# Attention scores as two 320-column halves in two PSUM banks, with the low-part pass as two 64-row products

## The chip, the cores and the metric

The kernel runs on one core of a Trainium2 chip. The metric is the time of one execution on the device in microseconds; lower is better. Of a core's engines these matter here: TensorE (PE in the profile, and PEld for its weight loads), VectorE (DVE), ScalarE (ACT), GpSimd (POOL) and SyncE (SP), the last two of which issue most of the DMAs.

## The reference

The reference is one layer of a diffusion backbone over 512 latent tokens and 128 prompt tokens: a projection, two kinds of attention, a gated merge, and a mixture of 16 experts. The change is in the attention scores. Kind A has 8 heads with two softmax maps each, kind B has 16 query heads on 4 key heads; the head size is 64 in both. A latent query sees 512 latent keys and 128 context keys, a prompt query only the 128 prompt keys.

```python
def diff_attention(q, k, v, lam, lambda_init, subln_g):
    scale = A_HEAD_DIM ** -0.5
    def block(qb):
        s = jnp.einsum('bqhnd,bkhnd->bhnqk', qb, k).astype(jnp.float32) * scale
        p = jax.nn.softmax(s, axis=-1)
        a = p[:, :, 0] - lam * p[:, :, 1]
        o = jnp.einsum('bhqk,bkhe->bqhe', a.astype(v.dtype), v)
        ...

def gqa_attention(q, k, v):
    ...
        qg = qb.reshape(b, nq, B_KV_HEADS, n_rep, B_HEAD_DIM)
        s = jnp.einsum('bqhgd,bkhd->bhgqk', qg, k).astype(jnp.float32) * scale
        p = jax.nn.softmax(s, axis=-1)
        o = jnp.einsum('bhgqk,bkhd->bqhgd', p.astype(v.dtype), v)
        ...
```

## The kernel before

Every number that TensorE multiplies in its fast 32-bit form (F32R in the code) is split into a high part and a low rest, and a product is made of passes over these parts. The kernel runs in stages: projection (units of one 128-token tile and one 512-column block, 24 products each; L1770 to L1772), attention, output branches, and experts. Each engine has its program written out by hand, and semaphores order them; there is no scheduler, so what an engine does next is the next line of its own loop.

The projection turns queries and keys so that the head dimension lies on partitions. The turned tiles wait in a ring of three staging tiles (`tst`), and GpSimd stores them to DRAM (`store_turned`, L2166) in two DMAs, one for even and one for odd heads: `q_scr` and `k_scr` hold, for each pair of parts, 64 rows of high parts and 64 rows of low parts.

Attention goes by bundles: eight of kind A (one head, two maps, five query tiles of which the last is the prompt's) and four of kind B (one key head, four query heads, five tiles each). Queries (`qtb`), keys (`ktb`) and values (`vb`) have two buffers each, chosen by the bundle's number. GpSimd loads the first bundle, SP the others: `load_qk` for a bundle waits until the scores of the bundle before the last are done (`s_ready`), `load_v` until its products with v are done. In `qtb` the 128 partitions are 64 high and 64 low parts of the queries. In `ktb` group 0 holds the keys' high parts on partitions 0 to 63 and again on 64 to 127, group 1 the low parts likewise; four DMAs of 64 partitions fill it. So a product of the 128 query rows with group 0 gives (high + low query) times high key, and one with group 1 adds (high + low query) times low key.

On PE, the loop over steps makes the scores of a map (`scores`, L1872), then turns p of an earlier job (`turn_p`, L1883), then multiplies with v for a still earlier one (`times_v`, L1900 in kind A, L1898 in kind B, there as 64-column products in the two halves of the array). A map's scores lie in one pair of PSUM banks, 640 columns in a row: 512 in the first bank and 128 in the second, with one pair for even and one for odd maps; so a map waits until the exponential of the map before the last (`e_done`) is done. VectorE takes the maximum of the row (L1366), ScalarE the exponential and its sum (L992), VectorE then the difference of two maps or the division, and ScalarE copies the turned p out of PSUM (L974). For a prompt tile a map is two products of 128 columns.

Elsewhere on PE, L1799 and L1800 make a modulation row: two 128-row products with 2 columns of weights, then two 12-row products.

Of the kernel before, what the change touches and what calls it, by code (L numbers as in the profile page):

```python
# [109 lines left out]
def hybrid_step(nc, t):  # L110

    with ExitStack() as ctx:
# [14 lines left out]
        k_scr = dram("k_transposed", (2, (MAPS_A + B_KV) // 2, P, KCOL))  # L127
# [26 lines left out]
        s7.close()  # L154
        w_parts = [sb("w_parts0", [P, 2, NC_CH, 2, CW], F32R)]
# [142 lines left out]
        for i in sorted(tst_no):  # L298
            for j in tst_no[i]:
                count[j % TST] += 32  # L300
                tst_sum[j] = count[j % TST]
# [141 lines left out]

        def group_bank(g):
            return (pair[2][:, 0:CW], pair[2][:, CW:], pair[3][:, 0:CW])[g % 3]
# [3 lines left out]
        def width(j):  # L449
            return P if jobs[j][3] == PROMPT else NKEY  # L450

        def load_qk(eng, bi, done):
# [8 lines left out]
            src = k_scr[h % 2:h % 2 + 1, MAPS_A // 2 + h // 2] if kind else k_scr[:, h]  # L461
            for g in range(2):
                for part in range(2):
                    eng.dma_start(ktb[s][HD * part:HD * part + HD, 0:nk, g].bitcast(F32),
                                  src[:, HD * g:HD * g + HD].rearrange("m p q -> p m q")).then_inc(done, 16)
# [378 lines left out]
        def _(act):  # L844
# [139 lines left out]
            for j in range(N_STEP):  # L984
                if j < NJ:
                    for m in [m for m in range(jobs[j][4], NM) if maps[m][0] == j]:
# [4 lines left out]
                        w = width(j)  # L991
                        act.activation(pbuf[:, m % PR, 0:w], spair(m)[:, 0:w], ACT.Exp, bias=nmax[:, m % RR:m % RR + 1],  # L992
# [139 lines left out]
        def _(dve):  # L1132
# [227 lines left out]
            for j in range(N_STEP):  # L1360
                if j < NJ:
                    for m in [m for m in range(jobs[j][4], NM) if maps[m][0] == j]:
# [3 lines left out]
                        dve.tensor_reduce(nmax[:, m % RR:m % RR + 1], spair(m)[:, 0:width(j)], AX.X, ALU.max,  # L1366
# [367 lines left out]
        def _(pe):  # L1734
# [125 lines left out]
            def scores(m):  # L1860
# [6 lines left out]
                q = qtb[s][:, r if kind else n, tt * P:(tt + 1) * P]  # L1867
                k = ktb[s][:, 0 if kind else n]
                runs = [(NKEY, 0, P)] if tt == PROMPT else [(0, 0, CW), (CW, CW, P)]
                for g in range(2):  # L1870
                    for k0, c0, w in runs:
                        last = pe.matmul(spair(m)[:, c0:c0 + w], q, k[:, g, k0:k0 + w], start=g == 0, stop=g == 1)  # L1872
# [246 lines left out]
        def _(pool):  # L2119
# [33 lines left out]
            def store_turned(i):  # L2153
# [11 lines left out]
                for half in range(2):  # L2165
                    pool.dma_start(place[half, p0:p0 + np_, :, col:col + P].rearrange("m (h d) q -> d (m h) q", h=2),  # L2166
                                   tst[HD * half:HD * half + HD, j % TST, 0:np_].rearrange(
                                       "d m h q -> d (m h) q").bitcast(F32)).then_inc(st, 16)
# [207 lines left out]
```

## Time and profile before

| | us |
|---|---|
| median of 3 runs | 1344.34 |
| lowest and highest run | 1342.39, 1352.52 |
| span of the profiled execution, first to last instruction | 1348.0 |
| from the first to the last score product, by the profile | 447.87 to 708.90 |

The profile shows one execution. Its time is known by its span; what lies around the span is not listed apart. Times of rows count from the span's start. PE's rows are products, PEld's the weight loads; a product's listed length holds the time until its result has landed, so the pace of products is read from their starts.

### The profile page before, as it was taken

How to read it: one execution, taken by the hardware profiler on the slowest of the kernel's cores; microseconds unless marked ns; L12 is line 12 of the kernel's file. 1: busy time of each engine (PE TensorE's matmuls, PEld its weight loads, DVE VectorE, ACT ScalarE, POOL GpSimd, SP SyncE). 2: the span in 40 equal slices, each digit the busy share in tenths (PEclk: the TensorE clock that was granted, in tenths of full speed). 3: DMA queues.
4: the chain of work that ended last, by engine and by line, in shares of the span. 5: the costliest groups of instructions: out<-in, count | busy, mean ns of one | idle time of the engine just before them, and what ended most of it. 6: DMA issues, size and time to landing. Idle time of an engine off the chain costs nothing.

```text
span 1348.0 us, 20612 instructions
## 1 busy us (share of the span) xinstructions
PE 1261.2 (94%) x6743; PEld 1010.6 (75%) x6743; DVE 951.3 (71%) x1720; ACT 660.3 (49%) x1051; POOL 215.6 (16%) x313
## 2 busy tenths in 40 slices
PE   7999999999999899999898999995799999999994
PEld 4777777777888788888786778784688888888862
DVE  5765531748471587878886544688899999999956
ACT  1522222222322477777673412223478788788833
POOL 0023221020222000011111000100131212112211
PEclk9899999999999899999999999996799999999997
DMA  9977665462546878634103534545899999999955
GB/s 348 295 251 236 211 225 180 154 222 86 185 131 199 201 179 197 197 105 131 48 19 90 172 110 155 200 157 211 318 375 377 363 389 386 385 386 373 381 193 113
DMA packets 150340, 301.07 MB, mean 223 GB/s; under 512 B 20381, under 2 KB 31197, under 8 KB 150265
## 3 DMA queue, kind: packets, MB, share of 16 engines
q1 hardware_dynamic: 122424, 232.72, 50.5%
q0 software_dynamic: 21920, 62.13, 14.7%
q10 hardware_dynamic: 5920, 5.24, 1.3%
q8 instruction: 44, 0.72, 0.2%
q14 instruction: 32, 0.25, 0.1%
HBM read 258.71 MB, written 53.38 MB: 232 GB/s over the span
## 4 chain that ended last, share of the span: by engine, by line
PE 79%; DVE 9%; DMA 6%; issue 2%; SPq 2%; ACT 1%; POOL 1%; DVEq 0%; ACTq 0%; POOLq 0%
PE psum_pair L1770 8%; PE psum_pair L1772 8%; PE psum_pair L1771 8%; PE psum_pair L2056 5%; PE psum_pair L2057 5%; PE psum_pair L1872 5%; PE psum_pair L2058 5%; PE psum_pair L1939 4%; PE psum_pair L1941 3%; PE psum_pair L1940 3%; PE psum_pair L1898 3%; PE psum_pair L1883 3%; DMA k_bundle<-k_transposed 3%; PE psum_pair L2072 3%; PE psum_pair L2071 3%; PE psum_pair L2073 3%
## 5 line engine op out<-in xcount | busy, mean ns | idle before, releaser
L1770 PE MATMUL psum_pair<-w_parts,h_hi 128*128 128x512 f32 x520 | 207.4, 399 | 3.0 <-DVE h_lo L1288 3.0
L1772 PE MATMUL psum_pair<-w_parts,h_lo 128*128 128x512 f32 x520 | 203.7, 392 | 0.0
L1771 PE MATMUL psum_pair<-w_parts,h_hi 128*128 128x512 f32 x520 | 203.3, 391 | 0.0
L1138 DVE TENSOR_TENSOR w_parts<-w_raw,w_parts 128x1024 fp32r<-128x1024 f32 x72 | 83.3, 1219 | 92.9 <-ACT w_parts L852 92.3
L992 ACT ACTIVATE p_unnormed<-psum_pair,minus_max 128x640 f32<-128x640 f32 (+1 forms) x160 | 113.4, 711 | 69.3 <-DVE minus_max L1366 67.9
L1872 PE MATMUL psum_pair<-k_bundle,q_bundle 128*128 128x512 f32 (+1 forms) x576 | 125.1, 346 | 14.0 <-ACT p_unnormed L992 9.6
L1366 DVE TENSOR_REDUCE minus_max<-psum_pair 128x1 f32<-128x640 f32 (+1 forms) x160 | 111.9, 715 | 33.6 <-PE psum_pair L1872 31.2
L1770 PEld LDWEIGHTS psum_pair<-w_parts,h_hi 128*128 128x128 f32 x520 | 98.2, 189 | 30.8 <-issue 11.6
L1872 PEld LDWEIGHTS psum_pair<-k_bundle,q_bundle 128*128 128x128 f32 x576 | 89.8, 197 | 34.9 <-issue 20.8
L1772 PEld LDWEIGHTS psum_pair<-w_parts,h_lo 128*128 128x128 f32 x520 | 98.0, 188 | 21.1
L1771 PEld LDWEIGHTS psum_pair<-w_parts,h_hi 128*128 128x128 f32 x520 | 98.3, 189 | 19.4
L1624 DVE TENSOR_TENSOR w_parts<-w_raw_b,w_parts 128x1024 fp32r<-128x1024 f32 x76 | 88.0, 1220 | 5.1 <-ACT w_parts L1056 5.1
L1624 DVE TENSOR_TENSOR w_lo_c<-w_raw_c,w_hi_c 128x1024 fp32r<-128x1024 f32 x76 | 88.5, 1219 | 1.5 <-ACT w_hi_c L1056 1.2
L1624 DVE TENSOR_TENSOR w_parts<-w_raw,w_parts 128x1024 fp32r<-128x1024 f32 x76 | 87.9, 1217 | 0.3 <-issue 0.3
L852 ACT CAST w_parts<-w_raw 128x1024 fp32r<-128x1024 f32 x72 | 70.3, 1049 | 30.2 <-PE psum_pair L1941 22.3
L1056 ACT CAST w_hi_c<-w_raw_c 128x1024 fp32r<-128x1024 f32 x76 | 74.9, 1051 | 5.1 <-DMA w_raw_c<-in_w_gate_up 4.2
L1056 ACT CAST w_parts<-w_raw 128x1024 fp32r<-128x1024 f32 x76 | 74.0, 1047 | 0.2 <-issue 0.2
L1056 ACT CAST w_parts<-w_raw_b 128x1024 fp32r<-128x1024 f32 x76 | 73.9, 1052 | 0.0
L974 ACT COPY p_turned<-psum_pair 128x512 f32<-128x512 f32 x126 | 71.2, 589 | 0.8 <-PE psum_pair L1883 0.8
L1939 PE MATMUL psum_pair<-w_parts,oA_turned_hi 128*128 128x512 f32 x160 | 64.8, 405 | 4.3 <-issue 2.7
L2056 PE MATMUL psum_pair<-w_parts,expert_in_hi 128*128 128x512 f32 x160 | 64.6, 404 | 1.0 <-DVE expert_in_lo L1629 1.0
L2057 PE MATMUL psum_pair<-w_parts,expert_in_hi 128*128 128x512 f32 x160 | 64.3, 402 | 0.0
(361 smaller groups left out, 2611.4 us busy)
## 6 DMA issues: line engine op xcount, KB each, us to landing
w_raw<-in_w_gate_up SPq DMA_DIRECT2D x76, 512.0 KB, 10.4
w_raw_c<-in_w_gate_up SPq DMA_DIRECT2D x72, 512.0 KB, 10.6
w_raw_b<-in_w_down SPq DMA_DIRECT2D x72, 512.0 KB, 10.0
w_raw<-in_w_in SPq DMA_DIRECT2D x52, 512.0 KB, 8.7
ada_raw<-in_w_ada SPq DMA_DIRECT2D x32, 512.0 KB, 7.6
k_bundle<-k_transposed SPq DMA_DIRECT2D x28, 384.0 KB, 8.7
q_transposed<-turned_staging POOLq DMA_DIRECT2D x40, 256.0 KB, 6.5
ada_raw_early<-in_w_ada SPq DMA_DIRECT2D x16, 512.0 KB, 8.7
```

Source lines behind the costliest of these rows:

```text
L992: act.activation(pbuf[:, m % PR, 0:w], spair(m)[:, 0:w], ACT.Exp, bias=nmax[:, m % RR:m % RR + 1], accum_out=rsum[:, m % RR:m % RR + 1]).t ...
L1056: act.copy(expert_hi(place, c), landing(place, c)).then_inc(hi_done, 1)
L1138: dve.tensor_tensor(w_parts[b % 2][:, 1, c], w_raw[:, c], w_parts[b % 2][:, 0, c].bitcast(F32), ALU.subtract).then_inc(lo_done, 1)
L1366: dve.tensor_reduce(nmax[:, m % RR:m % RR + 1], spair(m)[:, 0:width(j)], AX.X, ALU.max, negate=True).then_inc(nb_done, 1)
L1624: dve.tensor_tensor(expert_lo(place, c), landing(place, c), expert_hi(place, c).bitcast(F32), ALU.subtract).then_inc(lo_done, 1)
L1770: pe.matmul(out, a_hi, hi, start=kk == 0, stop=False)
L1771: pe.matmul(out, a_hi, lo, start=False, stop=False)
L1772: return pe.matmul(out, a_lo, hi, start=False, stop=kk == KD - 1)
L1872: last = pe.matmul(spair(m)[:, c0:c0 + w], q, k[:, g, k0:k0 + w], start=g == 0, stop=g == 1)
L1939: pe.matmul(out, a_hi[:, kk], hi, start=kk == 0, stop=False)
L2056: pe.matmul(out, xt_hi[:, kk], hi, start=kk == 0, stop=False)
L2057: pe.matmul(out, xt_hi[:, kk], lo, start=False, stop=False)
```

## The change

A latent map's 640 keys become two halves of 320, one in each bank of the pair, each from the bank's start. The first pass is two products over 128 rows: the query's high and low parts with the key's high part (`k[:, 0]`). The second pass is two products over 64 rows each: the query's high part with the key's low part, for the first half on partitions 0 to 63 and for the second on 64 to 127. The product of the two low parts is left out. For the second half the query's high part must lie on partitions 64 to 127 too: SP loads it once more, for kind A into the unused half of `qtb`, for kind B into a new buffer `qhb` in the place of an idle weight buffer. A prompt map is one product over 128 rows and one over 64.

`k_scr` now holds each part twice, in the layout of `ktb`, so that a bundle's keys are loaded by two DMAs over 128 partitions; GpSimd stores each key tile with four DMAs in place of two. Maximum and exponential read the map as two runs of 320 (`score_parts`); p itself lies as before.

```diff
-        k_scr = dram("k_transposed", (2, (MAPS_A + B_KV) // 2, P, KCOL))
+        k_scr = dram("k_transposed", (2, (MAPS_A + B_KV) // 2, 2, P, KCOL))
...
+        qhb = [sb(f"q_high_again{i}", [P, REP, NT * P], F32R, s3q) for i in range(2)]
...
-                count[j % TST] += 32
+                count[j % TST] += 32 if units[i][0] in ("q", "bq") else 64
...
+        KH = NKEY // 2
+
+        def score_parts(m, tile):
+
+            if tile == PROMPT:
+                return spair(m)[:, 0:P]
+            return spair(m)[:].rearrange("p (b c) -> p b c", b=2)[:, :, 0:KH]
...
             for half in range(2):
                 eng.dma_start(qtb[s][:, half:nq:2].bitcast(F32),
                               q_scr[half, pq:pq + nq // 2].rearrange("m p q -> p m q")).then_inc(done, 16)
-            src = k_scr[h % 2:h % 2 + 1, MAPS_A // 2 + h // 2] if kind else k_scr[:, h]
-            for g in range(2):
-                for part in range(2):
-                    eng.dma_start(ktb[s][HD * part:HD * part + HD, 0:nk, g].bitcast(F32),
-                                  src[:, HD * g:HD * g + HD].rearrange("m p q -> p m q")).then_inc(done, 16)
+                if kind:
+                    again = qhb[s][HD:, half:nq:2]
+                else:
+                    again = qtb[s][HD:, nq + half:2 * nq:2]
+                eng.dma_start(again.bitcast(F32), q_scr[half, pq:pq + nq // 2, 0:HD].rearrange("m p q -> p m q")).then_inc(done, 16)
+            for i in range(2):
+                if kind:
+                    eng.dma_start(ktb[s][:, 0, i].bitcast(F32), k_scr[h % 2, MAPS_A // 2 + h // 2, i]).then_inc(done, 16)
+                else:
+                    eng.dma_start(ktb[s][:, i].bitcast(F32), k_scr[i, h].rearrange("g p q -> p g q")).then_inc(done, 16)
...
-                        w = width(j)
-                        act.activation(pbuf[:, m % PR, 0:w], spair(m)[:, 0:w], ACT.Exp, bias=nmax[:, m % RR:m % RR + 1],
+                        tile = jobs[j][3]
+                        act.activation(unnormed_parts(m, tile), score_parts(m, tile), ACT.Exp, bias=nmax[:, m % RR:m % RR + 1],
...
-                        dve.tensor_reduce(nmax[:, m % RR:m % RR + 1], spair(m)[:, 0:width(j)], AX.X, ALU.max,
+                        dve.tensor_reduce(nmax[:, m % RR:m % RR + 1], score_parts(m, jobs[j][3]), AX.X if jobs[j][3] == PROMPT else AX.XY, ALU.max,
...
-                q = qtb[s][:, r if kind else n, tt * P:(tt + 1) * P]
+                cols = slice(tt * P, (tt + 1) * P)
+                q = qtb[s][:, r if kind else n, cols]
+                again = qhb[s][HD:, r, cols] if kind else qtb[s][HD:, 2 + n, cols]
                 k = ktb[s][:, 0 if kind else n]
-                runs = [(NKEY, 0, P)] if tt == PROMPT else [(0, 0, CW), (CW, CW, P)]
-                for g in range(2):
-                    for k0, c0, w in runs:
-                        last = pe.matmul(spair(m)[:, c0:c0 + w], q, k[:, g, k0:k0 + w], start=g == 0, stop=g == 1)
+                runs = [(NKEY, 0, P, q[0:HD], 0)] if tt == PROMPT else [(0, 0, KH, q[0:HD], 0), (KH, CW, KH, again, HD)]
+                for k0, c0, w, _, _ in runs:
+                    pe.matmul(spair(m)[:, c0:c0 + w], q, k[:, 0, k0:k0 + w], start=True, stop=False)
+                for k0, c0, w, high, p0 in runs:
+                    last = pe.matmul(spair(m)[:, c0:c0 + w], high, k[p0:p0 + HD, 1, k0:k0 + w], start=False, stop=True)
...
+                    for copy in range(2):
+                        pool.dma_start(k_scr[half, p0:p0 + np_, :, HD * copy:HD * copy + HD, col:col + P].rearrange(
+                            "m g d q -> d (m g) q"), src).then_inc(st, 16)
```

PE's order before, in a bundle of kind B: the last turn of one job, the product with v (ten products of 64 columns of v), the scores of a latent map, and the turns of the next job.

```order
L1883 MATMUL psum_pair<-identity,p_unnormed 128x128
L1898 MATMUL psum_pair<-p_turned,v_bundle 64x128 x10
L1872 MATMUL psum_pair<-k_bundle,q_bundle 128x512
L1872 MATMUL psum_pair<-k_bundle,q_bundle 128x128
L1872 MATMUL psum_pair<-k_bundle,q_bundle 128x512
L1872 MATMUL psum_pair<-k_bundle,q_bundle 128x128
L1883 MATMUL psum_pair<-identity,p_unnormed 128x128 x5
```

PE's order after, at the same place; the last two score products are the 64-row ones.

```order
L1908 MATMUL psum_pair<-identity,p_unnormed 128x128
L1923 MATMUL psum_pair<-p_turned,v_bundle 64x128 x10
L1895 MATMUL psum_pair<-k_bundle,q_bundle 128x320 x2
L1897 MATMUL psum_pair<-k_bundle,q_bundle 128x320
L1897 MATMUL psum_pair<-k_bundle,q_high_again 128x320
L1908 MATMUL psum_pair<-identity,p_unnormed 128x128 x5
```

The four products of a map stay four, at the same place among the others; their rows, columns and banks are what changes.

SP's order before, between two bundles of kind A: the values' last load, then queries, keys and values of the next bundle.

```order
L472 DMA v_bundle<-in_cache_a_v 128x128
L459 DMA q_bundle<-q_transposed 128x640 x2
L464 DMA k_bundle<-k_transposed 64x2x768 x4
L471 DMA v_bundle<-values_a 128x5x128
L472 DMA v_bundle<-in_cache_a_v 128x128
```

SP's order after, at the same place.

```order
L494 DMA v_bundle<-in_cache_a_v 128x128
L476 DMA q_bundle<-q_transposed 128x640
L482 DMA q_bundle<-q_transposed 64x640
L476 DMA q_bundle<-q_transposed 128x640
L482 DMA q_bundle<-q_transposed 64x640
L487 DMA k_bundle<-k_transposed 128x2x768 x2
L493 DMA v_bundle<-values_a 128x5x128
```

The keys' four DMAs of 64 partitions became two of 128, behind two more of 64 partitions for the queries' high parts; the values still come last.

## Rows read from the trace of the kernel before

**Rows 1.** The page, sections 1 and 2.
```profile
PE 1261.2 (94%) x6743; PEld 1010.6 (75%) x6743; DVE 951.3 (71%) x1720; ACT 660.3 (49%) x1051; POOL 215.6 (16%) x313
...
GB/s 348 295 251 236 211 225 180 154 222 86 185 131 199 201 179 197 197 105 131 48 19 90 172 110 155 200 157 211 318 375 377 363 389 386 385 386 373 381 193 113
```

**Rows 2.** Attention's parts: us, busy PE, PEld, DVE, ACT, POOL, PE clock, DMA share, GB/s.
```profile
447.87:565.38 117.51, 107.67 (x744) 96.24 (x745) 96.15 (x198) 86.84 (x233) 5.70 (x7) 0.96 0.76 194
565.38:708.90 143.52, 136.42 (x1268) 114.82 (x1268) 117.60 (x289) 104.76 (x251) 21.15 (x38) 0.99 0.28 82
```

**Rows 3.** Timeline of PE, a step of part A.
```profile
start us, us, engine line op out<-in xcount [idle before <-releaser]
476.93 1.57 PE L1872 MATMUL psum_pair<-k_bundle,q_bundle 128*128 128x512 f32 x8
478.33 0.71 PE L1883 MATMUL psum_pair<-identity,p_difference 128*128 128x128 f32 x5
478.88 1.28 PE L1900 MATMUL psum_pair<-v_bundle,p_turned 128*128 128x128 f32 x10
479.92 1.56 PE L1872 MATMUL psum_pair<-k_bundle,q_bundle 128*128 128x512 f32 x8
```

**Rows 4.** Timeline of SP and PE at the fourth bundle.
```profile
478.32 0.91 SPq L459 DMA_DIRECT2D q_bundle<-q_transposed  x2
479.27 3.46 SPq L464 DMA_DIRECT2D k_bundle<-k_transposed  x4
...
489.50 0.41 PE L1872 MATMUL psum_pair<-k_bundle,q_bundle 128*128 128x128 f32 x2 [0.24 <-ACT p_unnormed L992]
...
491.81 1.60 PE L1872 MATMUL psum_pair<-k_bundle,q_bundle 128*128 128x512 f32 x8 [0.62 <-DMA k_bundle<-k_transposed]
```

**Rows 5.** Timeline of PE, starts of the second and ninth bundle.
```profile
463.18 1.58 PE L1872 MATMUL psum_pair<-k_bundle,q_bundle 128*128 128x512 f32 x8 [0.38 <-DMA k_bundle<-k_transposed]
...
565.38 0.87 PE L1872 MATMUL psum_pair<-k_bundle,q_bundle 128*128 128x512 f32 x4
```

**Rows 6.** Timeline of PE in part B.
```profile
605.51 1.31 PE L1898 MATMUL psum_pair<-p_turned,v_bundle 128*64 128x128 f32 x20
606.75 0.91 PE L1872 MATMUL psum_pair<-k_bundle,q_bundle 128*128 128x512 f32 x4
...
608.86 0.71 PE L1883 MATMUL psum_pair<-identity,p_unnormed 128*128 128x128 f32 x5
609.50 0.77 PE L1898 MATMUL psum_pair<-p_turned,v_bundle 128*64 128x128 f32 x10
```

**Rows 7.** Timeline of PE, products of the projection.
```profile
442.26 0.39 PE L1770 MATMUL psum_pair<-w_parts,h_hi 128*128 128x512 f32 x1
442.49 0.39 PE L1771 MATMUL psum_pair<-w_parts,h_hi 128*128 128x512 f32 x1
```

**Rows 8.** Timeline of PE's weight loads (PEld), a prompt map.
```profile
600.38 0.30 PEld L1872 LDWEIGHTS psum_pair<-k_bundle,q_bundle 128*128 128x128 f32 x2 [0.17 <-issue]
...
600.62 0.62 PEld L1883 LDWEIGHTS psum_pair<-identity,p_unnormed 128*128 128x128 f32 x5
```

**Rows 9.** Timeline around the 12-row L1800, and its idle by line.
```profile
108.48 1.02 PE L1799 MATMUL psum_pair<-mod_parts,pick_cols 128*2 128x512 f32 x2 [0.98 <-DVE turned_staging L1226]
...
108.90 0.59 PE L1799 MATMUL psum_pair<-mod_parts,pick_cols 128*2 128x512 f32 x1
...
109.42 0.08 PEld L1800 LDWEIGHTS psum_pair<-ada_bias,pick_rows 12*2 12x2 f32 x2 [0.86 <-issue]
...
  issue: 6.9, 8
```

**Rows 10.** Timeline of PE's weight loads after a product with v.
```profile
606.75 0.53 PEld L1872 LDWEIGHTS psum_pair<-k_bundle,q_bundle 128*128 128x128 f32 x3 [0.17 <-issue]
```

**Rows 11.** Timeline of GpSimd, a key tile's store.
```profile
137.71 1.39 POOL L2166 DMA_DIRECT2D k_transposed<-turned_staging  x2 [4.53 <-DVE turned_staging L1226]
```

**Rows 12.** DMA issues of part A: line, KB each, us to landing.
```profile
v_bundle<-in_cache_a_v SPq DMA_DIRECT2D x6, 64.0 KB, 2.9
```

More of the change, by code:

```diff
@@ L154, in hybrid_step @@
         s7.close()
+        s3q = ExitStack()
+        qhb = [sb(f"q_high_again{i}", [P, REP, NT * P], F32R, s3q) for i in range(2)]
+        s3q.close()
         w_parts = [sb("w_parts0", [P, 2, NC_CH, 2, CW], F32R)]
@@ L442, in spair, with unnormed_parts @@
             return pair[m % 2]
+        KH = NKEY // 2
[3 more added lines that the diff above has]
+            return spair(m)[:].rearrange("p (b c) -> p b c", b=2)[:, :, 0:KH]
+        def unnormed_parts(m, tile):
+            if tile == PROMPT:
+                return pbuf[:, m % PR, 0:P]
+            return pbuf[:, m % PR].rearrange("p (b c) -> p b c", b=2)
         def group_bank(g):
@@ L2165, in store_turned @@
                 for half in range(2):
-                    pool.dma_start(place[half, p0:p0 + np_, :, col:col + P].rearrange("m (h d) q -> d (m h) q", h=2),
-                                   tst[HD * half:HD * half + HD, j % TST, 0:np_].rearrange(
-                                       "d m h q -> d (m h) q").bitcast(F32)).then_inc(st, 16)
+                    src = tst[HD * half:HD * half + HD, j % TST, 0:np_].rearrange("d m h q -> d (m h) q").bitcast(F32)
+                    if place is q_scr:
+                        pool.dma_start(q_scr[half, p0:p0 + np_, :, col:col + P].rearrange("m (h d) q -> d (m h) q", h=2),
+                                       src).then_inc(st, 16)
+                        continue
+                    for copy in range(2):
+                        pool.dma_start(k_scr[half, p0:p0 + np_, :, HD * copy:HD * copy + HD, col:col + P].rearrange(
+                            "m g d q -> d (m g) q"), src).then_inc(st, 16)
             def after(i):
```

## The prediction

> **What bounds the kernel now.** I read the page first: TensorE (PE) is busy for 94% of the span [rows 1]. That is an average, so I cut out the stage that the change touches, attention, from its first score product (447.87) to its last (708.90), and looked at its two parts apart [rows 2]: the differential part (A, eight bundles, 117.5 us) and the grouped-query part (B, four bundles, 143.5 us). In both PE is busiest, with 107.7 and 136.4; VectorE follows with 96.2 and 117.6. DMA is in use for 0.76 of part A, and for 0.28 of part B.
>
> A step of part A is one period of PE: two maps of scores at 476.93, the turns of p at 478.33, the product with v at 478.88, the next scores at 479.92 [rows 3], 2.99 us without a gap. The two maps take 1.40 of it, so one latent map takes 0.70. Between bundles something else rules. The keys of the bundle that starts at 491.81 were issued from 479.27 to 482.73, and PE waited 0.62 for them [rows 4]. Seven bundles from 463.18 to 565.38 take 14.60 each, while the one after which PE waits for nothing (463.18 to 476.93) takes 13.75 [rows 3, 5]. So some 0.85 per bundle, 6 us in all, go to late keys and what follows from them. In part B scores, turns and products with v follow each other on PE with no idle stretch marked; two latent maps are one round, 605.51 to 609.50, 3.99 [rows 6]. That part is PE's own.
>
> **The latent score product.** Before, a map is four products over 128 rows, of 512, 128, 512 and 128 columns. A 512-column product repeats every 0.228 [rows 7], 0.445 ns a column; 1280 columns are 0.57. The rest of the 0.70 stands at the short pieces: where a prompt map has two products of 128 columns, their first load and the turns' first load, 600.38 and 600.62, are 0.12 apart for each [rows 8], and the columns of one are only 0.06. A weight load of 128 columns paces it, at about 0.11. After, the first pass is two products of 320 columns, 2 x 0.142 = 0.28, each long enough to hide the next load. The second pass is two products of 64 rows by 320 columns, in two halves of the array and in two banks. If the two run at once, it is 0.142 more. That alone would be 0.43 instead of 0.70.
>
> **The price of changing the tile.** But 128 rows and 64 rows are different tiles of the array, and every map now enters the small one and leaves it. The trace of before has no 64-row product; the nearest row is a 12-row one. The 128-row products of L1799 are 0.42 to 0.43 apart (the two listed as 1.02 from 108.48, the second as 0.59 from 108.90), so the next is due at 109.33, and the load of the 12-row L1800 stands at 109.42; the same 0.86 of idle is found before it at all eight of its places (6.9 in 8) [rows 9]. That is 0.09 in which neither load nor product begins. The same stands where only the columns change: part B's product with v uses 64-column tiles. Five turns at 0.11 from 608.86 are due to end at 609.41, and the first product with v stands at 609.50; its ten pairs of 0.11 and a first load, from 605.51, end at 606.65, and the scores begin at 606.75 [rows 6]. Then the load itself is open, since nothing runs beside it: of the three score loads in 606.75 to 607.28 the last, 0.19 long by its row, began at 607.09 along with the second product; so the first product, 0.228 long, began at 606.86, 0.11 after its load [rows 10]. Where the tile stays, a load runs under the product before it, and neither is seen. So one change costs 0.095 + 0.11 = 0.20, and a map has two.
>
> The Trainium skill ("TensorEngine Tiling (Array Packing)", Key Properties) says that a change of the tiling mode, "not just tile", drains the engine. By that rule the step from one 64-row half to the other has no drain, and the two changes around the pair have one each; the trace agrees for 12 rows and for 64 columns, and no run here shows 64 rows.
>
> New latent map: 0.28 + 0.20 + 0.14 + 0.20 = 0.83 (the parts are rounded), so **+0.13** on 0.70. Bounds: +0.27 if the halves run one after another (0.142 more), -0.27 if the change of tile costs nothing (0.43). I take +0.13, because the 64-column halves of L1898 do run at once (twenty products in 1.24 us, where ten full-width ones take 1.04 [rows 3, 6]) and because the tile changes read above are all paid.
>
> The Trainium skill ("TensorE: Matmul & The Clock Gate", Part 3) gives a measured price of packing, 3.07 times for four row tiles. If two tiles lost as large a share, the pair would take 0.142 x 4 / 3.07 = 0.185, by an estimate from that page, and the sum would be 5 us more; no run here shows it.
>
> **The prompt map** (two products of 128 columns, now one over 128 rows and one over 64): 0.24 from load to load [rows 8] becomes 0.06 + 0.20 + 0.06 + 0.20 = 0.52, so +0.28. There is no pair here, and no saving.
>
> **The sum.** There are 64 latent and 16 prompt maps in each part. Part B: 64 x 0.13 + 16 x 0.28 = 8.3 + 4.5 = 12.8, all on the path. Part A: 64 x 0.13 = 8.3, and of the prompt maps half, 2.2, as the second of each pair waits for ScalarE anyway (0.24 at 489.50 [rows 4]). That makes a bundle of 13.75 + 10.5 / 8 = 15.05, longer than the 14.6 at which the keys hold it, so the 6 us of late keys go: 10.5 - 6.0 = 4.5. In all **+17.3**.
>
> **The rest, costed at nothing.** Keys: four loads of 64 partitions become two of 128, and two 64-partition copies of the queries' high parts join. SP issues six DMAs for them in 0.91 + 3.46 [rows 4], and it is six again. Bytes rise by 320 KB on 2.6 MB. The load now lasts 13.5 from issue to use (478.32 to 491.81). If 128 partitions move at the rate of the weights, 386 GB/s in a late slice against 194 in part A [rows 1, 2], keys take 1.57 MB / 386 = 4.1, queries 1.7, the copies at 194 another 1.7, and with 2.9 for the landing of even a 64 KB load [rows 12] it is 10.4. If nothing gets faster it is 14.5, issued 1.4 after a bundle's start: 15.9, over a bundle of 15.05 by 0.8. I take the former, since the weights are 128-partition loads, and keep 8 x 0.8 = 6 for the range. This queue also carries v, behind its own wait, and later weights; PE alone waits for them. GpSimd now stores each turned key tile twice: 18 stores with two more DMAs, 36 x 0.70 = 25 us of its queue [rows 11], on an engine that works for 16% of the span [rows 1]. What hides it is the ring of three staging tiles, 16 us deep at 24 products of 0.228 a unit; without that cover it would be up to 25. Maximum and exponential now read two runs of 320 in two banks, 640 elements as before; PE's lead over VectorE (11 us in part A, 19 in part B) hides 0.05 more on each.
>
> The profiled execution spans 1348.0, which is 3.7 above the median of 1344.34; what lies around the span is not shown. Both hold the same attention stage, so I add the sum to the median: 1344.3 + 17.3 = **1361.6**.
>
> **Rivals.** First, *no price for the row tile*: loads of the other tile go on under running products. For it: only a 12-row product speaks for a drain on rows. Against it: every change read in the trace is paid. Part B would lose 64 x 0.27 = 17.3, which takes PE's 136.4 to 119, just above VectorE's 117.6, so some 16 come through. Part A would fall to about 13.0 a bundle, between VectorE's 12.0 (96.2 / 8) and the unhindered 13.75, if the keys come in 10.4: 8 x 1.6 = 13. 1344 - 29 = 1315. It decides as soon as two changes cost less than 0.27 together. The span model of the Trainium skill ("TensorE: Matmul & The Clock Gate", Part 3) counts 4 ns per tile and no drain, which is this case; no run here shows row tiles.
> Second, *the drain alone*: the weight loads slip under it. Latent 0.28 + 0.095 + 0.14 + 0.095 = 0.62, -0.08; prompt +0.07. Part B -4.3, part A -5 and the late keys' 6: 1329.
> Third, *the halves do not overlap*, so the change does not do what it says: 0.142 more on 128 maps, 18: 1380. For it: no two row tiles run in this trace. Against it: the column tiles do.
>
> **How the numbers follow.** Forecast (1361.6) 0.62; no price 0.15; drain alone 0.11; no overlap 0.12. The forecast's own spread is 1354 to 1368 (6 us either way, the size of the term on keys). The range leaves out the first rival, 0.15, and runs from just below the second to just above the third, 1326 to 1382. One per cent, 13.4 us, is about what a measurement of this kernel can tell from no change; three runs spread over 10 us. Faster: the first rival and most of the second, 0.23. Same: the lower end of the forecast and the rest of the second, 0.17. Slower: 0.60.
>
> **What would show it.** In the profile after: a latent map of part B, from its first score load to the turns' first load, at 0.8 and not at 0.45 or 0.95; a gap of 0.09 before each 64-row load; two halves that start within 0.02 of each other; no DMA before the first scores of part A's bundles, which take 15 us; part B 13 us longer; the projection as long as before. A part A that still waits for keys, or scores that wait for VectorE, would break the second term.

## The result and the profile after

The changed kernel takes 1366.08 us (median of 4 runs, 1364.05 to 1367.36) against 1345.72 for the kernel before in the same runs; the ratio on record is 1.0133, 95% interval 1.0109 to 1.0157. It is slower: the medians differ by 20.4 us, and the ratio makes it 17.9, between 14.7 and 21.1. The forecast was 17.3. The profiled execution spans 1363.5, 15.5 more than before.

The page's busy line, the answer to [rows 1]: TensorE is listed as busy for 24 us more in the same number of products, some of it because the clock was lower.

```profile
PE 1285.2 (94%) x6743; PEld 1001.2 (73%) x6743; DVE 952.8 (70%) x1720; ACT 660.8 (48%) x1051; POOL 227.8 (17%) x349
```

Attention's two parts, the answer to [rows 2] (us; busy time of PE, PEld, DVE, ACT, POOL; granted clock, DMA share, GB/s), then the first two bundles, then the last bundle of part B.

```profile
447.73:572.00 124.27, 119.71 (x745) 91.96 (x745) 98.39 (x199) 89.08 (x236) 6.54 (x8) 0.92 0.70 209
572.00:725.80 153.80, 148.54 (x1268) 110.21 (x1268) 116.98 (x289) 104.79 (x248) 20.28 (x37) 0.98 0.31 88
447.73:481.70 33.97, 32.09 (x151) 23.40 (x151) 23.62 (x48) 19.95 (x52) 0.54 (x1) 0.70 0.52 170
689.94:725.72 35.78, 35.77 (x322) 26.10 (x320) 27.98 (x69) 25.27 (x61) 5.39 (x10) 1.00 0.07 20
```

Part A is 6.8 longer (117.51 before), part B 10.3 (143.52 before). The stage begins at 447.73, as before (447.87), and what follows it takes 637.7, against 639.1. So attention holds the whole change. Look also at the clock: 0.92 in part A where it was 0.96, and 0.70 in its first two bundles.

TensorE in a step of part A, the answer to [rows 3].

```profile
517.31 0.53 PE L1895 MATMUL psum_pair<-k_bundle,q_bundle 128*128 128x320 f32 x2
517.77 0.41 PE L1897 MATMUL psum_pair<-k_bundle,q_bundle 64*128 64x320 f32 x2
518.11 0.56 PE L1895 MATMUL psum_pair<-k_bundle,q_bundle 128*128 128x320 f32 x2
...
518.94 0.77 PE L1908 MATMUL psum_pair<-identity,p_difference 128*128 128x128 f32 x5
...
520.58 0.54 PE L1895 MATMUL psum_pair<-k_bundle,q_bundle 128*128 128x320 f32 x2
```

Two maps take 1.63 (517.31 to 518.94) in place of 1.40, and the step 3.27 in place of 2.99.

SP and PE around two bundles, the answer to [rows 4, 5].

```profile
483.25 0.43 SPq L476 DMA_DIRECT2D q_bundle<-q_transposed  x1
...
485.34 2.13 SPq L487 DMA_DIRECT2D k_bundle<-k_transposed  x2
496.36 0.53 PE L1895 MATMUL psum_pair<-k_bundle,q_bundle 128*128 128x320 f32 x2
...
556.64 0.62 SPq L482 DMA_DIRECT2D q_high_again<-q_transposed  x1
...
559.52 1.13 SPq L485 DMA_DIRECT2D k_bundle<-k_transposed  x2
572.00 0.56 PE L1895 MATMUL psum_pair<-k_bundle,q_bundle 128*128 128x320 f32 x2 [2.55 <-DMA k_bundle<-k_transposed]
```

The fourth bundle of part A starts without a DMA wait, and so do the other seven. But the first bundle of part B, which had no such wait before [rows 5], now waits 2.55 for its keys.

TensorE's weight loads over a latent and a prompt map of part B, the answer to [rows 6, 8, 10].

```profile
606.42 0.30 PEld L1895 LDWEIGHTS psum_pair<-k_bundle,q_bundle 128*128 128x128 f32 x2 [0.17 <-issue]
606.91 0.18 PEld L1897 LDWEIGHTS psum_pair<-k_bundle,q_bundle 64*128 64x128 f32 x1 [0.19 <-issue]
606.91 0.18 PEld L1897 LDWEIGHTS psum_pair<-k_bundle,q_high_again 64*128 64x128 f32 x1
607.26 0.53 PEld L1908 LDWEIGHTS psum_pair<-identity,p_unnormed 128*128 128x128 f32 x5 [0.16 <-DVE p_unnormed L1400]
607.75 0.19 PEld L1895 LDWEIGHTS psum_pair<-k_bundle,q_bundle 128*128 128x128 f32 x1
608.01 0.18 PEld L1897 LDWEIGHTS psum_pair<-k_bundle,q_bundle 64*128 64x128 f32 x1
608.27 0.53 PEld L1908 LDWEIGHTS psum_pair<-identity,p_unnormed 128*128 128x128 f32 x5
```

The latent map takes 0.84 (606.42 to 607.26; 0.83 was forecast), the prompt map 0.52 (607.75 to 608.27; 0.52 was forecast). The 0.16 ahead of the turns at 607.26 is put down to VectorE here; one map earlier, at 605.36, the same 0.16 is marked as issue, so VectorE does not explain it. The two 64-row loads stand at the same 606.91, and their products start 0.01 apart:

```profile
606.91 0.41 PE L1897 MATMUL psum_pair<-k_bundle,q_bundle 64*128 64x320 f32 x1
606.92 0.41 PE L1897 MATMUL psum_pair<-k_bundle,q_high_again 64*128 64x320 f32 x1
```

The Trainium skill ("TensorEngine Tiling (Array Packing)", Key Properties) says that changing the tiling mode, "not just tile", drains the engine. The trace agrees for 64 rows. The second product of the first pass starts at 606.68 and, at 0.147 a product, is through at 606.82; the next load stands at 606.91, 0.09 later. The halves, with a load of 0.11 and a product of 0.147 from 606.91, are through at 607.17, and the turns' load stands at 607.26, again 0.09 later. Between the two halves there is no such gap.

The loads, the answer to [rows 12] (KB each, median us to landing).

```profile
k_bundle<-k_transposed SPq DMA_DIRECT2D x14, 768.0 KB, 8.1
...
k_bundle<-k_transposed SPq DMA_DIRECT2D x8, 384.0 KB, 10.7
...
q_high_again<-q_transposed SPq DMA_DIRECT2D x8, 320.0 KB, 8.7
```

And GpSimd's store of a key tile, the answer to [rows 11].

```profile
137.54 2.77 POOL L2197 DMA_DIRECT2D k_transposed<-turned_staging  x4 [2.78 <-DVE turned_staging L1248]
```

It is twice as long, as costed (2.77 for 1.39), and the first score comes no later. [Rows 7, 9] belong to stages that the change leaves alone.

### The profile page after: what moved, and what is told of

The parts are those of the page before. It is cut to its first block, busy times and chain, and to the rows that moved or that the text cites. A ratio compares the mean times of both kernels' runs of the same rounds, so it can differ in the third digit from the quotient of the medians.

```text
span 1363.5 us, 20648 instructions
## 1 busy us (share of the span) xinstructions
PE 1285.2 (94%) x6743; PEld 1001.2 (73%) x6743; DVE 952.8 (70%) x1720; ACT 660.8 (48%) x1051; POOL 227.8 (17%) x349
## 4 chain that ended last, share of the span: by engine, by line
PE 85%; DVE 8%; DMA 3%; issue 1%; ACT 1%; SPq 1%; POOL 0%; DVEq 0%; ACTq 0%; POOLq 0%
PE psum_pair L1792 9%; PE psum_pair L1794 8%; PE psum_pair L1793 8%; PE psum_pair L1908 5%; PE psum_pair L2081 5%; PE psum_pair L2083 5%; PE psum_pair L2082 5%; PE psum_pair L1895 4%; PE psum_pair L1897 4%; PE psum_pair L1964 4%; PE psum_pair L1966 3%; PE psum_pair L1965 3%; PE psum_pair L1923 3%; PE psum_pair L2096 3%; PE psum_pair L2097 3%; PE psum_pair L2098 3%
## 5 line engine op out<-in xcount | busy, mean ns | idle before, releaser
L1794 PEld LDWEIGHTS psum_pair<-w_parts,h_lo 128*128 128x128 f32 x520 | 98.0, 188 | 21.1
L1895 PE MATMUL psum_pair<-k_bundle,q_bundle 128*128 128x320 f32 (+1 forms) x288 | 84.3, 366 | 9.3 <-ACT p_unnormed L1014 6.0
L2081 PE MATMUL psum_pair<-w_parts,expert_in_hi 128*128 128x512 f32 x160 | 64.2, 401 | 2.1 <-DVE expert_in_lo L1651 2.1
L1897 PE MATMUL psum_pair<-k_bundle,q_bundle 64*128 64x320 f32 (+1 forms) x224 | 65.7, 418 | 0.0
L1895 PEld LDWEIGHTS psum_pair<-k_bundle,q_bundle 128*128 128x128 f32 x288 | 47.4, 201 | 23.3 <-issue 18.9
## 6 DMA issues: line engine op xcount, KB each, us to landing
w_raw<-in_w_in SPq DMA_DIRECT2D x52, 512.0 KB, 10.3
```

What stands on the lines that cost most here:

```text
L1794: return pe.matmul(out, a_lo, hi, start=False, stop=kk == KD - 1)
L1895: pe.matmul(spair(m)[:, c0:c0 + w], q, k[:, 0, k0:k0 + w], start=True, stop=False)
L1897: last = pe.matmul(spair(m)[:, c0:c0 + w], high, k[p0:p0 + HD, 1, k0:k0 + w], start=False, stop=True)
L2081: pe.matmul(out, xt_hi[:, kk], hi, start=kk == 0, stop=False)
```

## The experiments

The theory: each score map pays two changes of tile, and that is more than the halves save. Rivals: the halves do not overlap, or the new loads, stores and two-bank reads are what costs. Each time below is compared with the kernel before in runs on the same chip, 1346.5 to 1348.4; as these medians differ by 2 us, a difference between two experiments is no finer than that.

**Second passes over 128 rows.** Halves, banks, stores and key loads stay; the 64-row products go, and with them the second copies of the queries' high parts.

```diff
-                runs = ... [(0, 0, KH, q[0:HD], 0), (KH, CW, KH, again, HD)]
+                runs = ... [(0, 0, KH), (KH, CW, KH)]
...
-                    last = pe.matmul(spair(m)[:, c0:c0 + w], high, k[p0:p0 + HD, 1, k0:k0 + w], start=False, stop=True)
+                    last = pe.matmul(spair(m)[:, c0:c0 + w], q, k[:, 1, k0:k0 + w], start=False, stop=True)
```

> The changed kernel, but with the second pass of the scores over 128 rows in both halves, so that no product has 64 rows; the product of the two low parts is made again, as in the kernel before, and the queries' high parts are not loaded twice. If the two tile changes of a map are what the change pays (theory), the first score product of a latent map and its turns' first load stand 4 x 0.142 = 0.57 apart, against 0.835 in the changed kernel and 0.70 before, and a prompt map falls from 0.52 to 0.24. TensorE then has 64 x 0.265 + 16 x 0.28 = 21 us less in each part than in the changed kernel. Part A (124.3 there) should take 103 to 110, since VectorE is busy for 98 of it; part B (153.8) should end between 133 and 143, because VectorE is busy for 117 and already before the change the scores waited for the exponential. In all 1326 to 1340. If instead the halves that do not overlap, the extra key stores or the reading of two banks were what the change pays (rivals), this kernel has the same stores and banks and would stay at 1355 or above.

Measured: 1339.07, ratio 0.9939 (0.9915 to 0.9963). It beats both kernels. The two parts:

```profile
447.38:556.35 108.97, 102.06 (x744) 94.53 (x745) 96.03 (x198) 86.49 (x233) 5.72 (x7) 0.98 0.62 209
556.35:699.30 142.95, 134.70 (x1269) 116.95 (x1268) 117.62 (x290) 104.69 (x251) 21.17 (x38) 0.98 0.25 83
```

Two latent maps of part A and one of part B on PE:

```profile
502.21 0.53 PE L1886 MATMUL psum_pair<-k_bundle,q_bundle 128*128 128x320 f32 x2
...
503.46 0.71 PE L1899 MATMUL psum_pair<-identity,p_difference 128*128 128x128 f32 x5
...
668.66 0.56 PE L1886 MATMUL psum_pair<-k_bundle,q_bundle 128*128 128x320 f32 x2
669.06 0.46 PE L1888 MATMUL psum_pair<-k_bundle,q_bundle 128*128 128x320 f32 x2
669.36 0.27 PE L1899 MATMUL psum_pair<-identity,p_unnormed 128*128 128x128 f32 x1
```

The rival on banks and stores falls: with both kept, the time is 27 below the changed kernel's, and part B 10.9 shorter. Not all of that is the tile changes, as the copies' loads are gone too; what those cost is told further down. But the time is at the top of what I expected, because the map is not 0.57. A 320-column product repeats every 0.15 (two from 669.06 to 669.36), so four take 0.60; in part A a map takes 0.62 (two from 502.21 to 503.46), and in part B 0.70, since the first load after the column tiles is open for 0.1. In the kernel before the same two spans are 0.70 [rows 3] and 0.75. So the short pieces cost 0.05 to 0.08 a map, and not 0.13.

**The same with the old key loads**: the kernel before with the columns split 320 and 320, and nothing else.

```diff
-                runs = [(NKEY, 0, P)] if tt == PROMPT else [(0, 0, CW), (CW, CW, P)]
+                runs = [(NKEY, 0, P)] if tt == PROMPT else [(0, 0, KH), (KH, CW, KH)]
```

> As the kernel before, with one edit: a latent map's columns are split 320 and 320 over the two banks in place of 512 and 128, all products over 128 rows, and maximum and exponential read the two runs. Keys are stored and loaded as before. Theory: a latent map takes 0.57 in place of 0.70 on TensorE, so part B loses up to 8 us and part A nothing or little, since its bundles are held at 14.6 by the late keys; 1336 to 1344. Rival (two banks cost VectorE or ScalarE time): maximum and exponential take longer than before and the time is 1346 or above.

Measured: 1345.86, ratio 0.9993 (0.9980 to 1.0007): no difference. Its bundles in part A lie between 13.4 and 15.3, as late keys still hold them; in part B the last bundle is 33.16 in place of 33.59. The two-bank reading costs nothing that shows, and the split by itself gains nothing.

**Only the new stores and key loads**, scores as before.

```diff
-            src = k_scr[h % 2:h % 2 + 1, MAPS_A // 2 + h // 2] if kind else k_scr[:, h]
-            for g in range(2):
-                for part in range(2):
-                    eng.dma_start(ktb[s][HD * part:HD * part + HD, 0:nk, g].bitcast(F32),
...
+            for i in range(2):
+                if kind:
+                    eng.dma_start(ktb[s][:, 0, i].bitcast(F32), k_scr[h % 2, MAPS_A // 2 + h // 2, i]).then_inc(done, 16)
```

> The kernel before with the new storing and loading of keys alone: two DMAs over 128 partitions per bundle, four stores per key tile; the scores as before, 512 and 128 columns over 128 rows. Theory: the load becomes short enough that no bundle of part A waits for keys, seven bundles fall from 14.6 to 13.75, and the time is 4 to 6 us below the kernel before, 1340; the extra stores hide, so the first score stays at 448. Rival (the loading, not the tile, makes the changed kernel slower): first scores later than 448 or bundles longer than 14.6, and a time of 1350 to 1366.

Measured: 1342.73, ratio 0.9959 (0.9940 to 0.9978). Its part A:

```profile
447.04:558.54 111.50, 104.32 (x744) 94.00 (x745) 96.02 (x198) 86.65 (x233) 5.73 (x7) 0.98 0.60 205
```

111.50 against 117.51 [rows 2]: the 6.0 that the prediction put on late keys. In number, that is: 0.9 of it lies in the first bundle (15.31 to 14.41), which waits for no keys in either kernel, so some 5 are left for the keys. The first score comes at 447.04, so 25 us more of GpSimd's queue are hidden. The rival on loading falls.

**Both second-pass halves on rows 0 to 63**, one after the other.

```diff
-                runs = ... [(0, 0, KH, q[0:HD], 0), (KH, CW, KH, again, HD)]
+                runs = ... [(0, 0, KH, q[0:HD], 0), (KH, CW, KH, q[0:HD], 0)]
```

> The changed kernel with both second-pass products of a latent map on rows 0 to 63, so that they cannot run side by side; loads, stores, columns and tile changes stay. Theory (the halves overlap in the changed kernel): each of 128 latent maps takes 0.142 longer, 0.98 in place of 0.835, and the time rises by 14 to 18 us over the changed kernel, to 1380 to 1384. Rival (the halves did not really run at once, their starts are only recorded together): the time stays within 3 us of the changed kernel.

Measured: 1382.22, ratio 1.0250 (1.0225 to 1.0274), 16 above the changed kernel. A map in part A:

```profile
517.39 0.54 PE L1895 MATMUL psum_pair<-k_bundle,q_bundle 128*128 128x320 f32 x2
517.86 0.56 PE L1897 MATMUL psum_pair<-k_bundle,q_bundle 64*128 64x320 f32 x2
518.35 0.56 PE L1895 MATMUL psum_pair<-k_bundle,q_bundle 128*128 128x320 f32 x2
```

From map to map it is 0.96, where the changed kernel has 0.80 (517.31 to 518.11). So the halves do run at once there, and save what was reckoned (0.16 here, 0.29 in a step of two maps); the loss is beside them. The estimate of 0.185 for the pair, which the prediction drew from the Trainium skill ("TensorE: Matmul & The Clock Gate", Part 3), does not hold here: the second half costs nothing that shows.

**Fewer changes of tile.** In kind A the first passes of two maps are made together, then both second passes.

```diff
+                for m in ms:
...
+                    for k0, c0, w, _, _ in runs:
+                        pe.matmul(spair(m)[:, c0:c0 + w], q, k[:, 0, k0:k0 + w], start=True, stop=False)
+                    parts.append((m, k, runs))
+                for m, k, runs in parts:
+                    for k0, c0, w, high, p0 in runs:
+                        last = pe.matmul(spair(m)[:, c0:c0 + w], high, k[p0:p0 + HD, 1, k0:k0 + w], start=False, stop=True)
```

> The changed kernel, but in kind A the first passes of a step's two maps are made one after the other, and then both second passes, so that two maps share one change into the 64-row tiles and one out of them. All products, columns, loads and stores stay, and kind B is untouched. If the price is per change of tile (theory), a step of two latent maps loses two changes of 0.20: its period falls from 3.28 toward 2.88, unless the maximum or the exponential is late, which held a step at 2.83 in the kernel with 128-row second passes. A bundle falls from 14.5 to 13.0 to 13.6, and the time from 1366 to 1352 to 1358. If the price hangs on each 64-row product or on its weight load (rival), the steps stay at 3.28 and the time at 1366.

Measured: 1376.41, ratio 1.0217 (1.0194 to 1.0240): 10 above the changed kernel, a clear miss. PE in a bundle's first step and in a later one:

```profile
484.96 0.88 PE L1897 MATMUL psum_pair<-k_bundle,q_bundle 128*128 128x320 f32 x4
...
486.26 0.77 PE L1912 MATMUL psum_pair<-identity,p_difference 128*128 128x128 f32 x5
...
512.28 0.53 PE L1897 MATMUL psum_pair<-k_bundle,q_bundle 128*128 128x320 f32 x2
513.06 0.53 PE L1897 MATMUL psum_pair<-k_bundle,q_bundle 128*128 128x320 f32 x2 [0.24 <-ACT p_unnormed L1014]
...
515.92 0.30 PE L1897 MATMUL psum_pair<-k_bundle,q_bundle 128*128 128x128 f32 x1
```

Where nothing waits, two maps take 1.30 (484.96 to 486.26) in place of 1.63: 0.33 for the two changes that are gone, 0.17 each, so the price does hang on the change. (With six times 0.15 for the products, the 1.30 leaves 0.20 for each of the two changes that stay.) But a step now takes 3.64 (512.28 to 515.92). The first map is complete only with the second, so its maximum and exponential start later, and the next step's first pass waits for the bank that this exponential reads. With two pairs of banks the chain became longer than TensorE's work.

**The first two bundles over 128 rows.**

```diff
+                if bi < 2:
+                    runs = [(k0, c0, w, q, None) for k0, c0, w, _, _ in runs]
...
```

> The changed kernel, but the first two bundles of kind A make their second pass over 128 rows in both halves (with the product of the low parts). In the changed kernel the granted clock is 0.50 from 451 to 470, and these two bundles take 16.55 and 17.42; with 128-row second passes everywhere they take 13.85 and 13.47. Theory (the 64-row products are what keeps the clock low after the stop at the start of attention): the granted clock is back by 460, the two bundles take 13.9 and 13.5, and the time falls by 5 to 7 us, to 1359 to 1361, of which 1.6 would be the tile changes alone. Rival (the low clock comes from the heavier loads at that place, which stay): the clock stays low until 470 and the time falls by 2 at most.

Measured: 1361.06, ratio 1.0088 (1.0058 to 1.0118). The two bundles:

```profile
450.03:478.08 28.05, 23.89 (x151) 21.44 (x151) 23.24 (x49) 19.26 (x51) 0.54 (x1) 0.88 0.65 206
```

28.05 at a clock of 0.88, against 33.97 at 0.70. The loads of that stretch are the changed kernel's, so they are not what held the clock.

**A shorter division in kind B**, in three kernels, to see whether part B is TensorE's own. VectorE divides only the first 64 columns of p and leaves the others undivided, so these kernels leave out work that the result needs.

```diff
-                        p = pbuf[:, m % PR, 0:w]
+                        p = pbuf[:, m % PR, 0:HD]
```

> The kernel before, with VectorE's division in kind B done for 64 columns only in place of 640 or 128 (the other columns stay undivided). It takes some 0.4 us per map from VectorE and leaves TensorE's work as it is. If part B is TensorE's own, as the prediction has it, nothing changes (1344 to 1348). If part B is held by the chain from scores over maximum, exponential and division back to TensorE (theory, from the kernel with 128-row halves, whose part B gained only 0.4 per bundle from 2.1 less on TensorE), a settled bundle of 33.6 falls by 1 to 2.5 and the time by 4 to 10 us.

> The changed kernel with VectorE's division in kind B done for 64 columns only in place of 640 or 128 (the others stay undivided). With the same edit the kernel before went from 33.59 to 32.68 in the last bundle of part B, so 0.9 of a bundle there was a wait on the chain through VectorE. Theory: in the changed kernel this wait is gone already, taken up by the tile changes, so its last bundle stays at 35.6 to 35.8, and against the shortened kernel before it is 3.0 to 3.2 longer, which is the 16 x 0.13 + 4 x 0.28 = 3.2 that the prediction put on a bundle; the time stays at 1363 to 1367. Rival (the tile changes are cheaper in part B than the prediction's price, and nothing was taken up): the last bundle falls by 0.9 too, to 34.9, and the time by 3 to 4.

> The kernel with 128-row second passes in halves of 320 columns, with the same shortened division in kind B (64 columns of 640 or 128 are divided). Theory (part B is held by the chain through VectorE): with VectorE relieved, the 0.13 per map that TensorE saves in part B comes through, 64 x 0.13 = 8 us; a settled bundle falls from 33.2 to 29.5 to 31, and the time from 1339 to 1325 to 1331, some 8 below the kernel before with the same shortened division. Rival (part B is TensorE's own and the saved columns were made up by something else on TensorE): no change from 1339.

Measured: in the kernel before 1343.84, ratio 0.9970 (0.9955 to 0.9984); in the changed one 1366.08, unchanged; with 128-row second passes 1337.47, 1.6 below the 1339.07 without the edit, which is within the runs' spread. The last bundle of part B, from its first to its last score product, in the kernel before,

```profile
675.35:708.94 33.59, 33.15 (x321) 27.66 (x320) 28.07 (x69) 25.00 (x61) 5.38 (x10) 1.00 0.07 21
```

in the kernel before with the short division,

```profile
673.13:705.81 32.68, 32.49 (x321) 27.54 (x320) 23.58 (x70) 24.64 (x61) 5.39 (x10) 1.00 0.07 22
```

and in the changed kernel with it:

```profile
690.04:725.69 35.65, 35.65 (x322) 26.09 (x320) 23.46 (x69) 25.38 (x61) 5.39 (x10) 1.00 0.07 20
```

TensorE has the same products in the first two, and the bundle falls by 0.91: that much was a wait for VectorE's chain. In the changed kernel VectorE's relief gives back 0.13 (35.78 to 35.65). So its tile changes had taken up the wait, and without it they cost 35.65 - 32.68 = 2.97 a bundle, against 3.2 forecast. The third kernel was expected to fall to 29.5 to 31 a bundle and stands at 32.09, 1.07 less than without the short division (33.16) and only 0.6 below the second: little was there to come through, since its maps are 0.05 shorter than before, and not 0.13.

**Prompt maps over 128 rows.**

```diff
-                runs = [(NKEY, 0, P, q[0:HD], 0)] if tt == PROMPT else ...
+                runs = [(NKEY, 0, P, q, None)] if tt == PROMPT else ...
...
```

> The changed kernel with the second pass of the prompt maps alone over 128 rows (with the product of the low parts there), so that prompt maps change no tile. Theory: each prompt map of part B gets 0.28 back, 4 in a bundle, so the last bundle falls from 35.8 to 34.7 to 35.0; in part A a prompt step waits for ScalarE anyway (1.75 both before and after the change) and gets back nothing; 1361 to 1363 in all. Rival (short 64-row products cost nothing extra): no bundle changes and the time stays at 1366.

Measured: 1362.65, ratio 1.0110 (1.0073 to 1.0147). The last bundle:

```profile
689.33:724.20 34.87, 34.86 (x322) 25.70 (x320) 28.13 (x70) 25.15 (x61) 5.39 (x10) 1.00 0.07 20
```

0.91 shorter, 0.23 for each of four prompt maps, where 0.28 was forecast. In part A a prompt step went from 1.75 to 1.51 in three bundles, where I had expected nothing.

**The copies for part B loaded early.**

```diff
+                if kind and bi < EARLY + 2:
+                    continue
...
+                if bi in (3, 4):
+                    load_again(sp, EARLY + bi - 3)
```

> The changed kernel with the second copies of the queries' high parts for the first two bundles of kind B loaded early, behind the loads of the fourth and fifth bundle of kind A, so that 320 KB less are under way ahead of the first bundle of kind B. Theory (the 64-partition copies make that bundle's loads late): the wait of 2.55 at 572.00 and the half clock behind it go, and the time falls by 3 to 5, to 1361 to 1363. Rival (the 640 KB of queries and the keys are late by themselves): the wait stays at 2 or more and the time at 1366.

Measured: 1365.16, ratio 1.0141 (1.0108 to 1.0175), so not faster by what can be told. The wait moved:

```profile
514.00 0.56 PE L1911 MATMUL psum_pair<-k_bundle,q_bundle 128*128 128x320 f32 x2 [1.60 <-DMA k_bundle<-k_transposed]
...
572.03 0.54 PE L1911 MATMUL psum_pair<-k_bundle,q_bundle 128*128 128x320 f32 x2
```

Part B now starts at once and its first bundle takes 37.81 in place of 39.25; but the copies stand ahead of a bundle of part A on the same queue, and that one waits 1.60. The copies of one bundle are two DMAs of 320 KB, so 640 KB and not the 320 KB of my expectation. At both places tried, the keys behind them are late; the cause is as the theory has it, the gain is not.

**The three mends together** (two bundles and the prompt maps over 128 rows, copies early).

```diff
-                runs = [(NKEY, 0, P, q[0:HD], 0)] if tt == PROMPT else [(0, 0, KH, q[0:HD], 0), ...
+                runs = [(NKEY, 0, P, q, None)] if tt == PROMPT else [(0, 0, KH, q, None), (KH, CW, KH, q, None)] if bi < 2 else ...
...
```

> The changed kernel with three edits together: prompt maps and the first two bundles of kind A make their second pass over 128 rows (with the product of the low parts there), and the second copies of the high parts for the first two bundles of kind B are loaded early. What is left of the change is the loading of the keys and the two tile changes in the 112 other latent maps. Theory: the side costs add up, 5 + 3 + 3 to 4, so the time is 1354 to 1357; above the kernel with the new loading alone (1343) there stay 11 to 14, which the tile changes cost. Rival (the tile changes themselves are cheap and the side costs are the whole loss): 1343 to 1348.

Measured: 1354.08, ratio 1.0050 (1.0033 to 1.0068). That is 12 us below the changed kernel, and 11 above the kernel with only the new loading (1342.73). Some 3 of the 11 are the moved wait (the two bundles around it take 16.21 and 15.89 in place of 14.5); the other 8 are, by subtraction, what the tile changes in 112 latent maps cost, and they do not go away with the side costs.

## Why the prediction was right, and where it was not

The mechanism of the price was right: two changes of tile in each map, 0.09 of empty time and 0.11 of open load in each. A latent map at 0.83, a prompt map at 0.52, halves that start together, bundles of part A that wait for no keys, an unchanged projection: the profile shows all of these. Two of the signs named ahead came out smaller: part A's undisturbed bundles take 14.5 to 14.8 and not 15, and part B is 10.3 longer and not 13. The first rival (no price) and the second (the drain alone) fall with the 0.84, the third with the kernel whose halves share their rows.

The total came within 5 us (1366.1 for 1361.6) in good part by luck, as two groups of errors cancel.

*Terms too large.* Both sums took the whole price to be on the path.
- Part A: 10.5 forecast. An undisturbed bundle, the fifth or sixth, takes 14.46, against 13.7 in the kernel with only the new loading: +0.8 in place of 1.31, 6.2 in all. The steps of 2.99 became 3.28, the full price, but the second step of a bundle (2.86) and its prompt step (1.76) did not change: TensorE had waits there that the longer scores filled.
- Part B: 12.8 forecast; 2.2 a bundle in place of 3.2. "That part is PE's own" was wrong. TensorE counts as busy for 33.15 of 33.59 in the last bundle, but the short division shows 0.91 of waiting. With it, the idle time of weight loads ahead of the scores falls from 2.2 in 13 places to 1.7 in 10, none over 0.2, and the one wait of the turns for ScalarE from 0.7 to 0.4. As the ends of products are modelled, such gaps are not all seen on PE's own row.

*Terms left out.*
- The clock. The first two bundles take 33.97, and 28.05 with 128-row products; less the tile price of two bundles, 1.6, that is 4.3 of low clock which the sum did not have.
- The first bundle of part B. I reckoned its load like kind A's, with copies of half the size, and found no wait. It waits 2.55, which makes the bundle before it 17.25, against 14.43 where the copies came early: 2.8. The half clock behind that wait is 1.4 more in part B (39.25 to 37.81).

For part A that gives 6.2 - 6.0 + 4.3 + 2.8 = 7.3, against 6.8 measured; for part B 4 x 2.2 + 1.4 = 10.2, against 10.3. What was over-priced, 8 us, and what was left out, 8.5, nearly balance. The profiles are one execution each, and the first two bundles of the kernels without 64-row products there differ by up to 4.5, so the term for the clock is the least sure.

*A working that was too large.* The prediction put 0.13 of the old map's 0.70 on short pieces; the kernel with 128-row halves gains 0.05 to 0.08 by dropping them. The 0.83 does not hang on this, as it is built from the new products and the changes, and the 0.70 was read. What hung on it was my expectation of the 128-row halves, whose middle, 1333, was 6 us too hopeful. It also has 0.142 for a product of 320 columns, where the rows have 0.146 to 0.15.

## What to carry to other kernels

Two 64-row products at once are worth one product, but entering and leaving their tile mode costs 0.2 us each here; as a pair of 0.15 us products saves 0.15, the mode must by these figures be held for about three pairs before it pays, and grouping them must not delay the engine that reads the result. A stage whose busiest engine shows no marked idle time can still have waits of 0.1 to 0.2 us in it: shorten another engine's work and see whether the stage moves before putting a whole price, or a whole saving, on the path. What helped here was the part that looked like a by-product: keys stored twice and loaded over 128 partitions.

## What the runs showed of the hardware

At the start of attention TensorE stands idle for 0.69 and, some 2 us later, for 1.17 (changed kernel, ahead of 447.73 and 450.64). In 13 of the 14 kernels' profiles the granted clock falls to half (1.2 GHz) there or in the 14 us behind it. In the changed kernel it stayed there from 451 to 470, though TensorE was busy for 5.00 of 5.00 between 455 and 460; with 128-row second passes in those two bundles it was at full (2.4 GHz) by 460. In all six kernels with 64-row products in the first two bundles, these took 32.5 to 37.1; in the eight without, 26.7 to 31.2. But the products do not do it by themselves: in part B the changed kernel's clock is at half from 573.3 to 576.7, behind the wait of 2.55, and from 658.7 to 662.0, behind a wait of 4.1 (3.8 to 4.5 at that place in every kernel), and back at full by 577 and 662.1, with 64-row products in every map. (In the kernel with shared rows it is at 0.51 from 669 to 690 at that place.) What else holds it down at the start stays open.

The same keys load faster over 128 partitions. In part A, the packets of 3072 bytes that carry them took 213 ns on average in the kernel before (four DMAs of 64 partitions to a bundle) and 130 ns in the kernel with only the new loading (two of 128); TensorE waited for keys at four bundles, 3.3 in all, and then at none. The layout of the keys in DRAM changed with it, so the number of partitions is not parted from that. The copies of 320 KB to 64 partitions took 8.7 to land and kind B's keys of 384 KB, queued behind them, 10.7; where the first copies of kind B were loaded early, those keys took 7.8.

The Trainium skill ("TensorE: Matmul & The Clock Gate", Part 3) says that a weight load overlaps running products only where its row group differs from theirs; a little earlier it names a background weight buffer as another case. Here a load overlaps products on the same 128 rows: in the kernel with 128-row halves the second pass's loads stand from 668.92, while the first pass's products run until 669.06. For the first of the two statements the measurement decides: it does not hold here.

```profile
668.92 0.34 PEld L1888 LDWEIGHTS psum_pair<-k_bundle,q_bundle 128*128 128x128 f32 x2
```
